# Expert stage as 96 units of 128 rows with pre-cast weights and scatter-add, in a hybrid decoder layer on eight cores

### Which function is being tuned?

```python
h2 = rms_norm(x1) * (1 + sc2) + sh2
logits = h2 @ w_router + b_router
top_val, top_idx = top_k(logits, 4); gates = softmax(top_val)
for each token and each chosen expert e:
    hc  = h2 @ w_up[e] + b_up[e]                 # 1024 -> 2048
    g   = min(hc[:1024], 7); lin = clip(hc[1024:], -7, 7)
    act = (lin + 1) * g * sigmoid(1.702 * g)
    y  += gate_e * (act @ w_down[e] + b_down[e]) # 1024 -> 1024
out = x1 + g2 * y
```

### Which lines change?

The f32 expert weights are cast to bf16 by 96 memory-to-memory DMAs that GpSimd issues during the recurrent and attention phases. Routing ranks each tile as it goes (a running sum of the one-hot rows), scatters its rows at once with a tail of token number, gates and expert numbers, into 2,048 places for each expert, and writes x1, with the gated down bias already added, to the output. From the counts it makes a table of 96 units of 128 rows. In the expert phase the rows are the stationary operand and the weights the moving one; three weight buffers each walk a third of the units, and a buffer's weights are fetched by an indirect DMA whose indices lie out of bounds, so that nothing is moved, where the unit has the expert of the one before in that buffer. Results are added to the output rows by an indirect DMA with accumulation. The combine phase and the zeroing of the row buffer are gone. The diff, cut to its core:

```diff
...
-CAP = 512
-NH = 4
-CH = 256
-NTOT = NE * CAP + NH * CH
+NU = 96
+XW = D + 32
+XROWS = NE * T
...
+    xg_d = nc.dram_tensor("xg_scr", [XROWS + 128, XW // 2], I32, kind="Internal").ap()
+    wupb_d = nc.dram_tensor("wupb_scr", [NE * 128, 16 * D], BF16, kind="Internal").ap()
+    wdnb_d = nc.dram_tensor("wdnb_scr", [NE * 128, 8 * D], BF16, kind="Internal").ap()
...
+        def cast_weights(e, i):
+            x, part = i // 3, i % 3
+            if part < 2:
+                rows = slice(x * D + part * 512, x * D + (part + 1) * 512)
+                e.dma_start(out=wupb[rows, :], in_=wup_rows[rows, :]).then_inc(*cast_out.tick(i))
+            else:
+                rows = slice(x * D, (x + 1) * D)
+                e.dma_start(out=wdnb[rows, :], in_=wdn_rows[rows, :]).then_inc(*cast_out.tick(i))
...
-                xg2 = xg_d[0:NTOT, :].rearrange("(e p r) d -> e p r d", p=128, r=2)
-                for i in range(NTOT // 256):
-                    e.dma_start(out=xg2[i], in_=zt).then_inc(*zero_out.tick("all"))
-                e.wait_ge(*zero_out.at("all"))
...
+                    if t < N and t % 2 == 1:
+                        cast_weights(e, t // 2)
...
+                    for i in range(8):
+                        cast_weights(e, 32 + hd * 8 + i)
...
+                    n = t - 3
+                    if 0 <= n < NT:
+                        e.wait_ge(*V.at("asum", n))
+                        if n >= 1:
+                            e.wait_ge(*V.at("rk4", n - 1))
+                        e.matmul(pb[5][:, 0:NE], lhsT=triu_bf, rhs=a_one[:, n, :], start=True, stop=False)
+                        e.matmul(pb[5][:, 0:NE], lhsT=ones_bf, rhs=a_sum[:, n, :], start=False, stop=True).then_inc(*P.tick("rank", n))
...
+                    n = t - 4
+                    if 0 <= n < NT:
+                        for nb in range(2):
+                            e.wait_ge(*P.at("bd", n, nb))
+                            if nb == 0 and n >= 2:
+                                e.wait_ge(*G.at("x1b", n - 2))
+                            e.tensor_tensor(out=corr[n % 2][:, nb * 512:(nb + 1) * 512], in0=pbtF[1], in1=g2b[:, nb * 512:(nb + 1) * 512],
+                                            op=ALU.mult).then_inc(*V.tick("corr", n, nb))
...
+                e.wait_ge(*modb_in.at("modb"))
+                for t in range(NT + 5):
+                    n = t - 1
+                    if 0 <= n < NT:
+                        b = n % 2
+                        e.wait_ge(*V.at("h2a", n))
+                        e.tensor_tensor(out=h2f[b], in0=h2f[b], in1=sh2b, op=ALU.add).then_inc(*G.tick("h2", n))
+                    n = t - 3
+                    if 0 <= n < NT:
+                        e.wait_ge(*V.at("dest", n))
+                        e.wait_ge(*V.at("gates", n))
+                        e.wait_ge(*A.at("h2b", n))
+                        for k in range(4):
+                            e.indirect_dma_start(out=xg_d[:, :], out_offset=bass.IndirectOffsetOnAxis(ap=dest_sb[:, n, k:k + 1], axis=0),
+                                                 in_=h2r[n % 4].bitcast(I32), in_offset=None).then_inc(*rows_out[n % 4].tick(n))
+                    n = t - 4
+                    if 0 <= n < NT:
+                        e.wait_ge(*V.at("corr", n, 1))
+                        e.tensor_tensor(out=x1t[n % 6], in0=x1t[n % 6], in1=corr[n % 2], op=ALU.add).then_inc(*G.tick("x1b", n))
+                        e.wait_ge(*G.at("x1b", n))
+                        e.dma_start(out=out_d[n * 128:(n + 1) * 128, :], in_=x1t[n % 6]).then_inc(*x1_out[n % 6].tick(n))
...
+                e.wait_ge(*cast_out.at(95))
...
+            def unit(t):
+                return (t % 3) * 32 + t // 3
...
+                def rows(t):
+                    e.indirect_dma_start(out=xr[t % 3].bitcast(I32), out_offset=None, in_=xg_d[:, :],
+                                         in_offset=bass.IndirectOffsetOnAxis(ap=xidx_sb[:, unit(t):unit(t) + 1], axis=0)).then_inc(*xr_in[t % 3].tick(t))
+
+                def up_weights(t):
+                    e.indirect_dma_start(out=wup[t % 3], out_offset=None, in_=wupb_d[:, :], bounds_check=top_row, oob_is_err=False,
+                                         in_offset=bass.IndirectOffsetOnAxis(ap=widx_sb[:, unit(t):unit(t) + 1], axis=0)).then_inc(*wup_in[t % 3].tick(t))
+
+                def up_bias(t):
+                    e.indirect_dma_start(out=bup[t % 3], out_offset=None, in_=b_up[:, :], bounds_check=top_expert, oob_is_err=False,
+                                         in_offset=bass.IndirectOffsetOnAxis(ap=bidx_sb[:, unit(t):unit(t) + 1], axis=0)).then_inc(*bup_in[t % 3].tick(t))
...
+                for t in range(NU + 1):
+                    if t < NU and t + 2 < NU:
+                        if t >= 1:
+                            e.wait_ge(*P.at("xT", t - 1))
+                            e.wait_ge(*V.at("gate", t - 1))
+                        rows(t + 2)
+                    if t + 3 < NU:
+                        e.wait_ge(*P.at("up", t))
+                        up_weights(t + 3)
+                        e.wait_ge(*V.at("l", t))
+                        up_bias(t + 3)
+                    if t >= 1:
+                        if t + 2 < NU:
+                            e.wait_ge(*P.at("down", t - 1))
+                            down_weights(t + 2)
+                        e.wait_ge(*V.at("y", t - 1))
+                        if t >= 2:
+                            e.wait_ge(*acc_out.at(t - 2))
+                        e.indirect_dma_start(out=out_d[:, :], out_offset=bass.IndirectOffsetOnAxis(ap=tok[(t - 1) % 2][:, 0:1], axis=0),
+                                             in_=yy, in_offset=None, compute_op=ALU.add).then_inc(*acc_out.tick(t - 1))
+                e.wait_ge(*acc_out.at(NU - 1))
+
...
+                def x_transposes(t):
+                    e.wait_ge(*xr_in[t % 3].at(t))
+                    if t >= 1:
+                        e.wait_ge(*A.at("xT", t - 1))
                     for k in range(8):
+                        m = e.transpose(pbt[0][:, k * 128:(k + 1) * 128], xr[t % 3][:, k:D:8], ident_bf)
+                    m.then_inc(*P.tick("xT", t))
+                def down(t):
+                    e.wait_ge(*V.at("act", t))
+                    if t >= 1:
+                        e.wait_ge(*A.at("aT", t - 1))
                     for k in range(8):
+                        m = e.transpose(pbt[1][:, k * 128:(k + 1) * 128], ac[:, k:D:8], ident_bf)
+                    m.then_inc(*P.tick("aT", t))
+                    e.wait_ge(*A.at("aT", t))
+                    e.wait_ge(*wdn_in[t % 3].at(t))
+                    if t >= 1:
+                        e.wait_ge(*V.at("y", t - 1))
+                    for k in range(8):
                         for nb in range(2):
+                            m = e.matmul(py[:, nb * 512:(nb + 1) * 512], lhsT=aT[:, k, :], rhs=wd(t, k, nb * 512), start=(k == 0), stop=(k == 7))
+                    m.then_inc(*P.tick("down", t))
+                x_transposes(0)
+                for t in range(NU):
+                    e.wait_ge(*A.at("xT", t))
+                    e.wait_ge(*wup_in[t % 3].at(t))
+                    if t >= 1:
+                        e.wait_ge(*V.at("g", t - 1))
+                    for k in range(8):
+                        for nb in range(2):
+                            m = e.matmul(pg[:, nb * 512:(nb + 1) * 512], lhsT=xT[:, k, :], rhs=wu(t, k, nb * 512), start=(k == 0), stop=(k == 7))
+                    m.then_inc(*P.tick("g", t))
+                    if t >= 1:
+                        e.wait_ge(*V.at("l", t - 1))
+                    for k in range(8):
+                        for nb in range(2):
+                            m = e.matmul(pl[:, nb * 512:(nb + 1) * 512], lhsT=xT[:, k, :], rhs=wu(t, k, D + nb * 512), start=(k == 0), stop=(k == 7))
+                    m.then_inc(*P.tick("up", t))
+                    if t + 1 < NU:
+                        x_transposes(t + 1)
+                    if t >= 1:
+                        down(t - 1)
+                down(NU - 1)
...
+                def x_evict(t):
+                    e.wait_ge(*P.at("xT", t))
+                    if t >= 1:
+                        e.wait_ge(*P.at("up", t - 1))
+                    e.activation(out=xT, in_=pbt[0][:, :].rearrange("p (a b) -> p a b", a=8), func=AF.Copy).then_inc(*A.tick("xT", t))
+                def a_evict(t):
+                    e.wait_ge(*P.at("aT", t))
+                    if t >= 1:
+                        e.wait_ge(*P.at("down", t - 1))
+                    e.activation(out=aT, in_=pbt[1][:, :].rearrange("p (a b) -> p a b", a=8), func=AF.Copy).then_inc(*A.tick("aT", t))
+                x_evict(0)
+                for t in range(NU):
+                    e.wait_ge(*V.at("gm", t))
+                    if t >= 1:
+                        e.wait_ge(*V.at("gs", t - 1))
```

(153 more changed lines are left out.)

564 lines of the change are left out of this document (162 added, 402 removed).

### What does the profiler show before the change?

How to read it: one execution, slowest core, us unless ns; L and a number is a source line. 1 busy time by engine, 2 the same in 40 slices (tenths; PEclk the granted TensorE clock), 3 DMA queues, 4 the chain that set the end, 5 groups by cost and what they waited for, 6 DMA issues and landing times.

```text
span 5955.6 us, 60031 instructions; the slowest of 8 cores (5871.1 to 5955.6 us)
## 1 busy us (share of the span) xinstructions
PE 4049.7 (68%) x18232; PEld 1760.6 (30%) x18232; DVE 2537.9 (43%) x4640; ACT 1704.2 (29%) x3059; POOL 598.5 (10%) x645
## 2 busy tenths in 40 slices
PE   6443333373779787797787974429989989989860
PEld 5311111131233222332323232314444444444430
DVE  1354344315232322323313033446666666666547
ACT  2464454422334343343433312111111111111110
POOL 0032232200000000000000000040000000000224
PEclk9766666686779777796867687659999999999985
DMA  5750000010000000000000022179999999999978
GB/s 172 218 185 0 7 8 0 0 29 9 6 6 1 6 1 6 6 1 6 6 0 1 1 53 73 51 189 193 193 194 197 194 193 195 199 195 199 198 185 303
DMA packets 244725, 547.86 MB, mean 92 GB/s; under 512 B 42368, under 2 KB 55104, under 8 KB 244032
## 3 DMA queue, kind: packets, MB, share of 16 engines
q0 software_dynamic: 169296, 319.87, 31.1%
q1 hardware_dynamic: 51728, 142.37, 7.5%
q10 hardware_dynamic: 23392, 81.80, 4.3%
HBM read 648.85 MB, written 143.13 MB: 133 GB/s over the span
## 4 chain that ended last, share of the span: by engine, by line
PE 54%; DVE 16%; issue 9%; ACT 8%; DMA 7%; POOL 4%; DVEq 1%; another core or an unknown queue 0%; ACTq 0%; POOLq 0%; SPq 0%; PEldq 0%
PE pb L1390 8%; PE pb L1394 8%; PE pb L883 5%; PE pb L834 4%; PE pb L1413 4%; PE pb L831 4%; PE pb L885 3%; PE pbt L1413 3%; PE pb L805 2%; PE pb L615 2%; PE pb L619 2%; DVE arena L525 1%; PE pb L1076 1%; POOL arena L572 1%; POOL arena L574 1%
## 5 line engine op out<-in xcount | busy, mean ns | idle before, releaser
L939 ACT ACTIVATE arena<-pb 128x512 bf16<-128x512 f32 (+1 forms) x832 | 473.0, 572 | 698.9 <-PE pb L834 512.2
L1390 PE MATMUL pb<-arena 128*128 128x512 bf16 (+1 forms) x2304 | 531.0, 375 | 101.3 <-DMA arena<-w_up 57.0
L1444 ACT ACTIVATE arena<-arena 128x512 f32<-128x512 f32 (+1 forms) x288 | 174.5, 606 | 1411.9 <-DVE arena L1473 1411.9
L1000 DVE RECIPROCAL arena<-pb 128x512 f32<-128x512 f32 x32 | 107.5, 3358 | 1014.1 <-PE pb L885 1014.1
L1394 PE MATMUL pb<-arena 128*128 128x512 bf16 (+1 forms) x2304 | 523.6, 371 | 0.0
L883 PE MATMUL pb<-arena 128*128 128x512 bf16 (+1 forms) x832 | 358.1, 430 | 42.7 <-ACT arena L939 39.6
L831 PE MATMUL pb<-arena 128*128 128x512 bf16 (+1 forms) x832 | 365.6, 439 | 30.5 <-ACT arena L939 21.7
L392 PE MATMUL pb<-arena 128*128 128x512 bf16 x384 | 162.7, 601 | 327.1 <-DVE arena L483 270.7
L885 PE MATMUL pb<-arena 128*128 128x512 bf16 (+1 forms) x832 | 360.6, 433 | 0.0
L1390 PEld LDWEIGHTS pb<-arena 128*128 128x128 bf16 x2304 | 226.8, 99 | 361.4 <-issue 123.3
L834 PE MATMUL pb<-arena 16*128 16x512 bf16 x704 | 313.3, 445 | 0.0
(11 more groups left out here) (254 smaller groups left out, 5968.9 us busy)
## 6 DMA issues: line engine op xcount, KB each, us to landing
arena<-w_up POOLq DMA_DIRECT2D x64, 2048.0 KB, 60.7
arena<-w_down POOLq DMA_DIRECT2D x32, 2048.0 KB, 74.7
yall_scr<-arena SPq DMA_DIRECT2D x69, 512.0 KB, 9.2
xg_scr<-arena SPq DMA_DIRECT2D x68, 512.0 KB, 18.1
yall_scr<-arena ACTq DMA_DIRECT2D x68, 512.0 KB, 8.2
arena<-xg_scr SPq DMA_DIRECT2D x32, 1024.0 KB, 23.9
arena<-ada_w POOLq DMA_DIRECT2D x16, 1024.0 KB, 7.2
arena<-b_down ACTq DMA_DIRECT2D x32, 512.0 KB, 15.6
```

The lines of the kernel that those rows point to most:

```text
L939: e.activation(out=pT[ci % 3][:, 0:nq], in_=pb[ci % 2][:, 0:nq], func=AF.Exp, scale=SCALE).then_inc(*A.tick("exp", n))
L1390: m = e.matmul(pb[bb * 2][:, 0:nn], lhsT=wup[wb][:, k, f * 128:(f + 1) * 128], rhs=xeT[:, k, 0:nn], start=(k == 0), stop=(k == 7))
```

### What were the times without the change?

| What | Value |
|---|---|
| Time, three runs | 5990.72, 6119.92, 6124.52 us; median 6119.92 |
| Span of the profiled execution (slowest core; others 5871.1 to 5954.4) | 5955.6 us |
| TensorE (PE) busy | 4049.7 us (68%) |
| VectorE (DVE) busy | 2537.9 us (43%) |
| ScalarE (ACT) busy | 1704.2 us (29%) |
| GpSimd (POOL) busy | 598.5 us (10%) |
| Chain that ended last | PE 54%, DVE 16%, issue 9%, ACT 8%, DMA 7%, POOL 4% |
| DMA moved | 547.86 MB; memory read 648.85 MB, written 143.13 MB |
| First to last `w_out` matmul (L1076, routing) | 3577.6 to 3832.4 us |
| First to last row scatter of routing (L1271) | from 3868.38 us, 64 issues 1.27 us apart |
| First transpose of the experts, last result add (L1373, L1495) | 3970.0 to 5784.6 us |
| Attention's projections (L782), first to last | 1411.6 to 3229.1 us |
| ScalarE copy of 128x1024 to bf16 (L1109), mean | 1057 ns |
| Issue of one indirect DMA on GpSimd (L1271), mean | 971 ns |

### What did the forecast say?

The prediction took TensorE to bound the expert stage, with DMA mostly hidden: experts -235, combine -171, routing -65, casts +25, sum -446 from 5991 us, giving 5545 us, range 5300 to 5840.

### What happened to the run time?

The edit cost 3.0% of the run time.

The kernel after the change took 6218.17 us (median of five runs, 6167.05 to 6281.36), against 6020.35 us (5990.72 to 6124.52) before: a ratio of 1.030, 95% interval 1.022 to 1.038. The change makes the layer slower.

What follows compares the result with a forecast made beforehand.

Steps and rivals of the forecast that it cites:

- What bounds the stage after the change: Expert stage: TensorE at 1410 us for 96 units, plus 190 us of crowding; about 1600 us instead of 1835.
- TensorE's work in a unit: Expert stage: 48 matmuls and 16 transposes, 11.5 + 1.6 us, plus 1.6 us waiting for ScalarE's copy; 14.7 us.
- DMA hides but for some crowding: Expert stage: weight loads about 810 us, rows and writes 250 to 400, hidden under TensorE on average; crowding adds 190.
- The way to the slower side: Casts cost 150 us, weight loads stall accumulating writes 23 us each, experts exceed 2100 us; about 6170 us; slower 0.08.
- The 25 us put in for them: Casts before the experts: late weights of a phase or head and issue on GpSimd cost perhaps 25 us.
- The combine stage goes, 171 us: Combine stage: it goes whole, saving 171 us.
- Routing 65 us shorter: Routing: about 120 of 390 us behind the last tile shrink to some 25; tiles add perhaps 30; 65 less.
- perhaps 30: Routing's tiles: more work on VectorE and GpSimd for each tile, perhaps 30 us in all.

### Why was the prediction wrong?

The prediction was 5545 us, faster by 446; the kernel became slower by 3.0% (1.022 to 1.038 as a ratio). The step that failed is the expert stage's time: it was put at the larger of two engines' work and the landing of the result write at nothing, but for 190 us beside weight loads, while the landing stood in the way round of every unit.

The main cause is a wait for a buffer of 512 bytes that is two deep. In the expert stage VectorE copies each unit's 128 token numbers into one of two small tiles, and before that must wait until the accumulating write of the unit two before, which reads the same tile, has landed. That write is issued only after that unit's down projection, which runs in the same turn of the loop, so all steps of a unit stand in one row: landing, VectorE's bias and minimum, ScalarE's sigmoid and two copies, down projection, result pass, issue, flight, landing. The usual turn takes 20 to 21.5 us, and VectorE waited 838 us in all at that copy. With a third buffer for the token numbers alone the kernel took 5514.67 us, a ratio of 0.925 to the kernel before (0.918 to 0.933) in place of 1.030: some 10% of the time hung on that one wait.

Step by step:

- **What bounds the stage after the change: wrong.** The prediction took the larger of TensorE's time (14.7 us a unit) and the DMA's, plus 190 us of crowding, 1600 us in all, 235 less than before. It counted the busy time of each engine, and VectorE's wait for a write only where weight loads delay that write; the wait at the head of each unit, ahead of everything VectorE does, was not followed through. Measured: 22.8 us a unit, 2168 us from the first to the last token copy; on core 5 the experts took 2187 us where they had taken 1789, 398 more.
- **TensorE's work in a unit: right in kind.** It was put at 14.7 us: 11.5 of matmuls, 1.6 of transposes, 1.6 of waiting for ScalarE's copy. Once the third buffer had cut the loop, the median unit took 13.5 us, with 10.5 us of matmuls and a wait for the copy of 2.0 us (148 us in 76 units). From the first to the last token copy it was 1495 us.
- **DMA hides but for some crowding: right, once the loop is cut.** With the third buffer, the units' mean of 15.7 us over their median of 13.5 makes some 216 us, against 190 predicted; the waits left there are 257 us for writes in 28 units and 109 us for gathered rows in 15, up to 18 and 23 us in one. The busy share of the DMA fell from 1.03 to 0.50, and was 0.70 with the loop cut. With nearly all weight loads taken out of the slower kernel, it still took 5998.47 us and 20.5 us a unit, so the traffic was not what held it; the loads cost some 185 us on top.
- **The way to the slower side: wrong in its reason.** It named about 6170 us, close to what came, from slow memory-to-memory casts (150 us) and weight loads that stall the write by 23 us each; that the time is near is luck. The casts cost nothing that shows: the four cores of the second die reached routing's first matmul between 27 us sooner and 8 us later than before, with the zeroing of the row buffer gone from the same stretch. The 25 us put in for them in the forecast was not found either. Units with loads were about 4 us longer than others (waits of 11 to 13.8 us where the usual is 7 to 8).
- **The combine stage goes, 171 us: right**, there is no such stage left.
- **Routing 65 us shorter: wrong.** From its first matmul to the experts' first it took 461 us after, 456 before. The tail behind the last tile did shrink, from 201 to 98 us, more than predicted; but the tiles' loop grew from 255 to 362 us, where "perhaps 30" was put in. The addition of the shift, moved to GpSimd, stood there behind four row scatters, an output addition and an output write of older tiles, and TensorE waited for it. With the addition alone put back on VectorE, the loop took 298 us.

With the third buffer the kernel saved 7.5%, about as much as the 446 us of 5991 (7.4%) that were forecast for the change. That is luck in part: on the slowest core of its profile the experts took 1517 us, more of a gain than the 235 us forecast, and routing gained nothing.

The low clock adds to the loop rather than causing it. The granted clock of the expert stage was 0.80 of full speed, against 0.93 before. In a usual turn TensorE idles 7.2 us ahead of the down projection, whose 16 matmuls of 512 columns then take 5.3 us, 0.43 us apart at first, which is the 1.2 GHz level; the 16 of the first up half, behind it, take 3.6 us. The down projection's busy time was 541.5 us over the stage, and 392.0 us with the third buffer, at a granted clock of 0.91: 150 of the 673 us by which the third buffer shortened the stage.

### What carries over to other kernels?

Before adding up engine times for a software pipeline, follow each buffer's release back around the loop: from the wait at the head of a stage to the instruction that ends it, with all program order of every engine between. If the way round holds a DMA's landing and all the unit's work, that sum is the unit's time, however idle the engines are; the smallest buffer counts as much as the largest, and here four bytes a partition more gave 10%. A small task that a critical engine waits for does not belong in a helper engine's order behind work that itself waits for others: taken out of GpSimd's order, an addition of 2.3 us shortened routing's loop by 64 us. Whether it would do as well in GpSimd's order ahead of the scatters was not run.

### What did the runs show of the hardware?

- An indirect DMA of 128 rows of 4 KB that adds into memory let its waiter go on 6.3 us after the start of its issue, where no weight load was beside it; without the addition that was 3.5 us, and the issue took 1.00 us instead of 1.62. The Trainium skill, "DMA: Bandwidth & Descriptors", section "Anatomy of one DMA — SWDGE (gpsimd) path", has a fit of 2.0 us plus the bytes over 436e3: an estimate of 3.2 us for these 512 KB. The plain write's 3.5 us is near it, and the adding write's further 2.8 us come on top.
- An indirect load whose indices are all out of bounds still costs its issue: with the weights loaded only three times, the 96 issues of the up weights took 998 ns each in the median, as in the kernel after, which loads at every change of expert. Such an empty load landed 2.1 us after its issue.
- Casting 403 MB of weights from f32 to bf16 inside memory, beside the recurrent and attention phases, cost those phases little or nothing, in slices of mostly 50 to 115 GB/s: from the first merge, ahead of attention, to the first matmul of routing, beside 64 of the 96 casts, the four cores of the second die took 7 us less to 8 us more than before.
